# Hybrid RG-LRU and pooling decoder block on eight cores: middle products in unsplit fp32, second sets of banks and tiles, reordered transfers and panels

## What was changed

The gate products, P, G, pool and pp are one unsplit fp32 matmul each; their casts, subtractions and the scaling of panels fall away, and their weights are read from whole panels with a place of their own. The own columns of x arrive as a separate tensor xs, which GpSimd scales by g_mix. Chunks take turns between two sets of four PSUM banks, which gates and projections share, and between two sets of R, I, S and X. VectorE takes all x low halves after chunk 0, and the products of the input gate, from GpSimd. The first chunk's x and weights come as one transfer per k tile; x of chunk 1 is issued ahead of the row tiles. The first four pg panels are cast into places of their own, during down; all low halves of panels are VectorE's. The last norm sums eight squares on TensorE, and the output leaves in five pieces of a layout that the host puts in order.

```diff
-            steps += [("L", 0, 0), ("L", 0, 1), ("stat", 0), ("L", 0, 2), ("L", 0, 3)]
+            steps += [("L", 0, m) for m in range(GROUPS)]
+        elif t == 1:
+            steps += [("L", 1, 0), ("stat", 0), ("L", 1, 1), ("L", 1, 2), ("stat", 1), ("gates", 0, 0), ("gates", 0, 1),
+                      ("L", 1, 3)]
         else:
-            first = [("L", t, 0), ("gates", t - 1, 0), ("L", t, 1), ("L", t, 2), ("stat", t), ("gates", t - 1, 1)]
-            if t == 1:
-                first = [("L", 1, 0), ("L", 1, 1), ("stat", 1), ("gates", 0, 0), ("L", 1, 2), ("gates", 0, 1)]
-            if t == CHUNKS - 1:
-                first = [("L", t, 0), ("gates", t - 1, 0), ("L", t, 1), ("stat", t), ("L", t, 2), ("gates", t - 1, 1)]
-            steps += first + [("L", t, 3)]
+            steps += [("L", t, 0), ("stat", t), ("gates", t - 1, 0), ("L", t, 1), ("L", t, 2), ("gates", t - 1, 1),
+                      ("L", t, 3)]
     steps += [("P", 0), ("gates", CHUNKS - 1, 0)] + [("P", i) for i in range(1, PIECES)] + [("gates", CHUNKS - 1, 1)]
     steps += [("G", i) for i in range(PIECES)]
-    steps += [("pp", m) for m in range(2)] + [("pool", m) for m in range(GROUPS)]
-    steps += [("pp", m) for m in range(2, DT // 2)]
+    steps += [("pool", m) for m in range(GROUPS)] + [("pp", m) for m in range(DT // 2)]
     steps += [("out", half, m) for half in range(2) for m in range(DT)]
...
-    steps += [("pg", m) for m in range(PG_FIRST)] + [("rms", 2)] + [("pg", m) for m in range(PG_FIRST, DT)]
+    steps += [("pg", 0), ("rms", 2)] + [("pg", m) for m in range(1, DT)]
...
+def bank_of(t, m):
+
+    return GROUPS * (t % 2) + m
...
+        u_at = room(max(2 * DT * tile, 4 * 2 * CHUNK * 4 + DT * WINP * 4))
+        X = [[place(f"X{i}{p}", [P, 2, CHUNK], F32, u_at + (2 * i + p) * 2 * CHUNK * 4) for p in range(PAIRS)]
+             for i in range(2)]
...
+        xs = place("xs", [P, DT, WINP], F32, u_at + 4 * 2 * CHUNK * 4)
...
-        R, I, S = ([place(f"{n}{p}", [P, 2, CHUNK], F32, r_at + (2 * i + p) * 2 * CHUNK * 4) for p in range(PAIRS)]
-                   for i, n in enumerate(("R", "I", "S")))
...
+        R, I, S = ([[place(f"{n}{s}{p}", [P, 2, CHUNK], F32, (whi_at, r_at)[s] + (2 * i + p) * 2 * CHUNK * 4)
+                     for p in range(PAIRS)] for s in range(2)] for i, n in enumerate(("R", "I", "S")))
...
+        homes = ([x0 + i * PANEL * 4 for i in range(2 * PIECES)]
+                 + [wlo_at + 2 * PANEL * 4, wlo_at + 3 * PANEL * 4] + [x1 + i * PANEL * 4 for i in range(DT)] + [w0])
+        whole = [place(f"whole{n}", [P, PANEL], F32, o) for n, o in enumerate(homes)]
...
             for k in range(DT):
-                sync.dma_start(xraw[0][:, k, :], x_tiles[:, k, 0:CHUNK]).then_inc(x_first[k], 16)
-                if k == 0:
-                    sync.dma_start(par[:], par_d).then_inc(par_in, 16)
-                sync.dma_start(wl_raw[:, k, :], wl_d[:, k, :]).then_inc(wl_in[k], 16)
+                begin = DT + 2 * k * CHUNK if k else 0
+                sync.dma_start(opening[:, begin:DT + 2 * (k + 1) * CHUNK], first_d[:, begin:DT + 2 * (k + 1) * CHUNK]
+                               ).then_inc(first_in[k], 16)
+            sync.dma_start(par[:], par_d).then_inc(par_in, 16)
+            for i in range(PIECES):
+                x_piece(1, i)
             for j in range(ROWS):
                 row_tile(j)
-            for i in range(PIECES):
-                x_piece(1, i)
-            sync.dma_start(gw_raw[:], gw_d).then_inc(gw_in, 16)
+            sync.dma_start(gw[:], gw_d).then_inc(gw_in, 16)
             for j in range(ROWS, 2 * ROWS):
                 row_tile(j)
...
-            for n in range(RAW_RING):
+                if t == 2:
+                    sync.dma_start(xs[:], x_own).then_inc(xs_in, 16)
+                    whole_panel(AT["pp", 0])
+                    whole_panel(AT["pool",])
+
+            sync.wait_ge(pe_step, STEP["L", LAST - 1, GROUPS - 1])
+            for n in range(AT["pp", 0]):
+                whole_panel(n)
+            for n in range(NATIVE, NATIVE + RAW_RING):
                 panel(n)
-            for n in range(RAW_RING, SCALED):
+            sync.wait_ge(pe_step, STEP["L", LAST, GROUPS - 1])
+            sync.dma_start(p_own[:], p_d).then_inc(p_in, 16)
...
+            for n in range(NATIVE + RAW_RING, len(PANELS)):
...
+            pieces = [(0, 2), (2, 4), (4, 6), (6, 7), (7, 8)]
+            for begin, end in pieces:
+                sync.wait_ge(out_ready, end)
+                sync.dma_start(out_d[:, begin:end, :], OUT[:, begin:end, :]).then_inc(written, 16)
...
+            def projection(t, m, tiles=range(DT)):
+                if t > 1 and tiles[0] == 0:
+
+                    if m < PAIRS:
+                        pe.wait_ge(tanh_done, 2 * PAIRS * (t - 1) - 2 + m + 1)
+                    else:
+                        pe.wait_ge(gates_read, PAIRS * (t - 1))
+                if m == GROUPS - 1:
                     pe.wait_ge(rstd_ready, t + 1)
...
             def row_stat(t):
 
                 pe.wait_ge(row_rstd, t + 1)
-                if t:
-                    pe.wait_ge(z_ready, PAIRS * t)
+                if t == 1:
+                    pe.wait_ge(rstd_ready, 1)
+                elif t > 1:
+                    pe.wait_ge(gates_read, PAIRS * (t - 1))
...
             def gates(t, p):
-                pe.wait_ge(gw_lo_done, 1)
-                pe.wait_ge(xc_lo, PAIRS * t + p + 1)
-                pe.wait_ge(gates_read, PAIRS * t + p)
-                if t == 0:
-                    pe.wait_ge(rstd_ready, 1)
+                pe.wait_ge(gw_in, 16)
+                pe.wait_ge(xc_ready, PAIRS * t + p + 1)
+                pe.wait_ge(z_ready, PAIRS * (t + 1))
+                if p:
+                    pe.wait_ge(gates_read, PAIRS * t + p)
                 for gate in range(2):
                     for j in range(2):
                         w = gate * GROUPS + 2 * p + j
-                        mm = products(ps[:, 4 + 2 * gate + j, :], gw_hi[:, w, :], gw_lo[:, w, :],
-                                      Xhi[p][:, j, :], Xlo[p][:, j, :], True, True)
+                        mm = pe.matmul(ps[:, bank_of(t, 2 * gate + j), :], gw[:, w, :], X[t % 2][p][:, j, :],
+                                       start=True, stop=True)
...
             for i in range(WARM):
-                pe.matmul(ps[:, 7, :], Xhi[0][:, 0, 0:P], Xhi[0][:, 0, :], start=True, stop=True)
-            for k in range(DT - FIRST_LAST):
+                pe.matmul(ps[:, 7, :], warm[:, 0:P], warm[:], start=True, stop=True)
+            pe.wait_ge(x_hi_done, 1)
+            pe.wait_ge(w_begun, 1)
+            for m in range(GROUPS):
+                pe.matmul(ps[:, m, :], wl_hi[:, 0, m * P:(m + 1) * P], xhi[0][:, 0, :], start=True, stop=False)
+            pe.wait_ge(x_first_lo, 1)
+            for m in range(GROUPS):
+                pe.matmul(ps[:, m, :], wl_hi[:, 0, m * P:(m + 1) * P], xlo[0][:, 0, :], start=False, stop=False)
+            pe.wait_ge(wl_lo_done, 1)
+            for m in range(GROUPS):
+                pe.matmul(ps[:, m, :], wl_lo[:, 0, m * P:(m + 1) * P], xhi[0][:, 0, :], start=False, stop=False)
...
-                if m == 1:
-                    row_stat(0)
             projection(1, 0)
+            row_stat(0)
             projection(1, 1)
+            projection(1, 2)
             row_stat(1)
             gates(0, 0)
-            projection(1, 2)
+            projection(1, 3, range(DT - 2))
             gates(0, 1)
-            projection(1, 3)
+            projection(1, 3, range(DT - 2, DT))
             for t in range(2, CHUNKS):
                 projection(t, 0)
+                row_stat(t)
                 gates(t - 1, 0)
                 projection(t, 1)
-                if t == LAST:
-                    row_stat(t)
                 projection(t, 2)
-                if t < LAST:
-                    row_stat(t)
                 gates(t - 1, 1)
                 projection(t, 3)
 
             def by_panel(name, i, first, width):
 
                 n = AT[name, i]
-                pe.wait_ge(*lo_made(n))
+                pe.wait_ge(whole_in[n], 16)
+                pe.wait_ge(xs_scaled, 2 * i + 2)
+                if i == 0 and name == "P":
+                    pe.wait_ge(gates_read, PAIRS * LAST)
                 for m in range(GROUPS):
-                    if i == 0:
-
-                        pe.wait_ge(*((zp_ready, m // 2 + 1) if name == "G" else (z_ready, PAIRS * LAST + m // 2 + 1)))
+                    if i == 0 and name == "G":
+                        pe.wait_ge(zp_ready, m // 2 + 1)
                     for e in range(2):
                         k, w = 2 * i + e, slice(e * LRU + m * P, e * LRU + (m + 1) * P)
-                        mm = products(ps[:, m, 0:width], whi[n % RING][:, w], wlo[n % RING][:, w],
-                                      xhi[LAST % 2][:, k, first:first + width],
```

(310 more changed lines are left out.)

460 lines of the change are left out of this document (195 added, 265 removed).

## What the kernel has to compute

```python
def rms_norm(x, g):
    y = xf * lax.rsqrt(jnp.mean(xf * xf, axis=-1, keepdims=True) + EPS)
    return (y * g.astype(jnp.float32)).astype(x.dtype)
...
def rg_lru(x, w_a, b_a, w_x, b_x, lam):
...
    r = jax.nn.sigmoid(jnp.einsum('bshi,hij->bshj', xh, w_a.astype(jnp.float32)).reshape(bsz, s, D_LRU) + b_a.astype(jnp.float32))
    i = jax.nn.sigmoid(jnp.einsum('bshi,hij->bshj', xh, w_x.astype(jnp.float32)).reshape(bsz, s, D_LRU) + b_x.astype(jnp.float32))
    log_a = -LRU_C * r * jax.nn.softplus(-lam.astype(jnp.float32))
    a = jnp.exp(log_a)
    mult = jnp.sqrt(-jnp.expm1(2.0 * log_a))
    _, h = lax.associative_scan(_lin_rec_combine, (a, mult * (i * xf)), axis=1)
    return h.astype(x.dtype)
...
def reference(x, p, ...):
        u = rms_norm(h, g_mix[i])
        z = u @ w_in[i]
        z_lru = z[..., :D_LRU]
        z_gate = z[..., D_LRU:2 * D_LRU]
        z_pool = z[..., 2 * D_LRU:]
        xc = causal_dwconv(z_lru, w_conv_lru[i], b_conv_lru[i])
        y_lru = rg_lru(xc, w_a[i], b_a[i], w_x[i], b_x[i], lam[i]) * jax.nn.gelu(z_gate)
        y_pool = multiscale_pool(z_pool, w_pool[i], b_pool[i], pool_scale[i])
        h = h + jnp.concatenate([y_lru, y_pool], axis=-1) @ w_out[i]
        v = rms_norm(h, g_ffn[i])
        up = causal_dwconv(v @ w_up[i], w_conv_ffn[i], b_conv_ffn[i])
        gate = up[..., :D_FF]
        val = up[..., D_FF:]
        h = h + (jax.nn.gelu(gate) * val) @ w_down[i]
        q = rms_norm(h, g_ple[i])
        h = h + jax.nn.sigmoid(q @ w_ple_gate[i] + b_ple_gate[i]) * (p[i] @ w_ple_proj[i])
    return rms_norm(h, g_final)
```

## Baseline

| what | value |
|---|---|
| time, median of 3 runs | 488.62 us (486.91 to 489.97) |
| profiled execution, time and span | 488.72 us, 486.9 us (cores 479.3 to 486.9) |
| granted TensorE clock, mean of the cores | 0.935 to 0.952 |
| busy: PE, DVE, ACT, POOL | 423.9, 389.0, 302.0, 130.8 us |
| DVE busy from 0 to 220 us (sum of its windows) | 180.0 us |
| first matmul of L, last matmul of L | 13.5 us, 147.9 us |
| first matmul of P, first of out half 0 | 152.9 us, 207.5 us |
| chain enters the second half of out | 224.7 us |
| last matmul of pg | 472.4 us |
| xlo by GpSimd (8 of 128 by 1024) | 21.5 us busy, 2699 ns each |
| xlo by VectorE (4 of the same size) | 4.8 us busy, 1214 ns each |
| z_halo copies in front of Z (8) | 6.9 us busy, 862 ns each |

### One profiled run, no edit

How to read it: one execution, slowest core, us unless ns; L and a number is a source line. 1 busy time by engine, 2 the same in 40 slices (tenths; PEclk the granted TensorE clock), 3 DMA queues, 4 the chain that set the end, 5 groups by cost and what they waited for, 6 DMA issues and landing times.

```text
span 486.9 us, 7387 instructions; the slowest of 8 cores (479.3 to 486.9 us)
## 1 busy us (share of the span) xinstructions
PE 423.9 (87%) x2894; PEld 394.6 (81%) x2894; DVE 389.0 (80%) x573; ACT 302.0 (62%) x445; POOL 130.8 (27%) x76
## 2 busy tenths in 40 slices
PE   3898996984996975595999999999999999999981
PEld 2776874872785965595999999999999999999980
DVE  1659889899889995798889999988999973553695
ACT  1676895635969569244777766666666454444742
POOL 0008282576475601000000000000000355454421
PEclk9999997999797999597999999999999999999995
DMA  7998845400002462342654555655555556556202
GB/s 135 298 315 280 239 178 172 172 1 0 0 1 56 140 226 76 131 131 63 197 175 160 186 177 195 188 182 202 178 176 176 174 175 215 174 196 183 98 2 86
DMA packets 24851, 74.40 MB, mean 153 GB/s; under 512 B 2416, under 2 KB 4848, under 8 KB 24816
## 3 DMA queue, kind: packets, MB, share of 16 engines
q1 hardware_dynamic: 24816, 73.92, 47.6%
HBM read 72.86 MB, written 1.05 MB: 152 GB/s over the span
## 4 chain that ended last, share of the span: by engine, by line
PE 50%; DVE 25%; POOL 7%; ACT 6%; issue 5%; SPq 4%; DMA 2%; DVEq 0%; ACTq 0%; POOLq 0%
PE ps L441 50%; DVE X L1056 7%; POOL X L940 5%; DVE wlo L1002 4%; DMA I<-x_rows 2%; POOL xlo L928 2%; DVE S L1088 2%; SPq L397 1%; ACT whi L671 1%; SPq L383 1%; SPq L394 1%; DVE Z L1040 1%; DVE Xlo L1070 1%; DVE I L1076 1%; DVE I L1082 1%
## 5 line engine op out<-in xcount | busy, mean ns | idle before, releaser
L1002 DVE TENSOR_TENSOR wlo<-raw,whi 128x1024 fp32r<-128x1024 f32 x83 | 104.0, 1279 | 32.8 <-ACT whi L671 31.7
L441 PE MATMUL ps<-Uhi,whi 128*128 128x258 f32 (+1 forms) x448 | 127.2, 284 | 0.0
L441 PE MATMUL ps<-Uhi,wlo 128*128 128x258 f32 (+1 forms) x448 | 126.4, 282 | 0.0
L441 PE MATMUL ps<-Ulo,whi 128*128 128x258 f32 (+1 forms) x448 | 126.3, 282 | 0.0
L671 ACT ACTIVATE whi<-raw 128x1024 fp32r<-128x1024 f32 x99 | 101.7, 1053 | 31.3 <-PE ps L441 31.1
L919 POOL TENSOR_TENSOR wlo<-raw,whi 128x1024 fp32r<-128x1024 f32 x16 | 39.5, 2468 | 226.6 <-ACT whi L671 226.6
L441 PEld LDWEIGHTS ps<-Ulo,whi 128*128 128x128 f32 x448 | 84.9, 190 | 0.1
L441 PEld LDWEIGHTS ps<-Uhi,whi 128*128 128x128 f32 x448 | 84.6, 189 | 0.1
L441 PEld LDWEIGHTS ps<-Uhi,wlo 128*128 128x128 f32 x448 | 84.4, 188 | 0.0
L441 PE MATMUL ps<-xhi,wl_hi 128*128 128x512 f32 x128 | 53.0, 414 | 15.8 <-DVE wl_lo L1111 6.5
L1056 DVE SCALAR_TENSOR_TENSOR X<-Z,par,X 128x512 f32<-128x512 f32 x48 | 51.2, 1118 | 5.0 <-POOL X L940 5.0
(11 more groups left out here) (170 smaller groups left out, 869.0 us busy)
## 6 DMA issues: line engine op xcount, KB each, us to landing
raw<-panels SPq DMA_DIRECT2D x99, 512.0 KB, 4.2
xraw<-xT SPq DMA_DIRECT2D x12, 512.0 KB, 9.3
rows<-x_rows SPq DMA_DIRECT2D x6, 512.0 KB, 12.7
xraw<-xT SPq DMA_DIRECT2D x8, 256.0 KB, 9.6
wl_raw<-w_l SPq DMA_DIRECT2D x8, 256.0 KB, 10.2
R<-x_rows SPq DMA_DIRECT2D x3, 512.0 KB, 14.2
S<-x_rows SPq DMA_DIRECT2D x3, 512.0 KB, 16.5
H<-xT SPq DMA_DIRECT2D x1, 1032.0 KB, 6.0
```

The lines of the kernel that those rows point to most:

```text
L441: mm = pe.matmul(out, w, x, start=first and i == 0, stop=last and i == 2)
L1002: v.tensor_tensor(wlo[n % RING][:], raw[n % RAW_RING][:], f32(whi[n % RING][:]), ALU.subtract).then_inc(panel_lo_dve, 1)
```

## Expected

VectorE was taken to pace the kernel until the second half of out, TensorE behind it. That half starting at 196 instead of 224.7 us, the tail nearly unchanged, gave 488.6 - 29 = 460 us, range 446 to 474.

## Measured

Change in run time: -8.9%.

The kernel takes 444.18 us (median of four runs, 444.02 to 447.99) against 488.69 us before it: ratio 0.911, 95% interval 0.9054 to 0.9167. The forecast was 460 us with 446 to 474 as its range, so the way was right and the gain, 44.5 us instead of 29, lay beyond the range.

The account below looks back on a forecast made before the run.

Parts of the forecast that it names:

- VectorE paces the kernel ahead of the output projection's second half, and TensorE behind it: Whole kernel: VectorE sets the pace before 224.7 us, TensorE's matmuls behind it, 1080 of them in 129.7 us.
- removed casts and halves less the work taken over give 17 us: VectorE ahead of the second half of out: some 37 us lost, 20 us taken over, net -17 us.
- The taken instructions: Work VectorE takes over: eight x low halves at 1.21 us and eight input gate products at about 1.3 us.
- The panels' halves: VectorE ahead of 224.7 us: it loses ten low halves of panels at 1.28 us each.
- The small copies at the chunks' edges (halo copies): VectorE ahead of 224.7 us: it loses about 7 us of these copies.
- the taps get 5 to 10 us faster without GpSimd's overlap: Convolution: GpSimd's own start and VectorE's overlapping taps (1.12 us average, 0.66 best) run faster, another 5 to 10 us.
- the start gives 3 to 5 us: Kernel's beginning: x of chunk 1 ahead of the rows starts things 3 to 5 us sooner.
- the second half of out starts at 196 us (185 to 205): Output projection: its second half begins between 185 and 205 us, likeliest 196, instead of 224.7.
- the walk through the engines' queues: Walking VectorE and TensorE in order gave the second half of out beginning at 185 to 205 us, likeliest 196.
- unsplit fp32 costs TensorE about 13 us, hidden below VectorE's chain: Gates, P, G, pp and pool add about 13 us of TensorE; its products end near 170 us, below VectorE's chain.
- second sets of banks and of R, I and S remove waits: Chunks: the second set of banks and of R, I, S and X removes waits; no separate size given.
- the tail gains at most 1 us: Behind the last product: the tail stays about 14 us, at most 1 us less.

## Looking back

### Why the prediction was right in its direction and too small in its gain by 16 us

The main cause of the 44.5 us is that VectorE's queue ahead of the output projection's second half got shorter, and that this queue was the pace. That second half began at 224.7 us before and at 180.2 us after, the same 44.5 us. VectorE was busy for 184.6 of the 224.7 us and for 150.9 of the 180.2, so 33.7 us are work that it no longer does, and 18.1 of these are the convolution taps, which ran faster once GpSimd no longer held them up. The other 10.8 us are less idle time on VectorE. TensorE was busy for about as long in both (173.9 and 172.8 us), but idled for 51 us before and for 7.4 after.

Three runs bear on this. Ten subtractions of 1.24 us put back on VectorE, for which TensorE did not wait, cost 13.3 us: what VectorE's queue alone gets longer by, the kernel after gets longer by too. Unsplit gate products alone, in the kernel before, took 12.2 us of subtractions away from VectorE (and nine casts from ScalarE) and gained 9.5 us. And with x low halves and input gate products back on GpSimd, VectorE had 20 us less of its own, but its taps took 24.7 us more, TensorE waited 6.4 us for GpSimd's halves, and the kernel was 11.2 us slower.

**That VectorE paces the kernel ahead of the output projection's second half, and TensorE behind it: right for the kernel before.** Behind it the pace stayed 0.120 us for a matmul. After the change both engines are full from the first P on (TensorE 53.0 and VectorE 51.9 of 53.2 us).

**That removed casts and halves less the work taken over give 17 us: right in size.** VectorE's work fell by 33.7 us, 15.6 without the taps. The taken instructions were priced at 1.21 and 1.3 us and took 1.22 and 1.23 us. The panels' halves gave less than the 12.8 us forecast: 15 ahead of the second half before, 8 after, 9.0 us, as three halves of out panels are now made there that were made later. The small copies at the chunks' edges (halo copies) gave 7.5 us (8.5 to 1.0), and most of that was GpSimd's doing too: four of eight took 0.68 to 2.36 us instead of 0.16 and ended with a GpSimd instruction. Casts and other small instructions gave the rest.

**That the taps get 5 to 10 us faster without GpSimd's overlap: the step that failed by most.** They got 18.1 us faster (51.2 to 33.1 us). The prediction held a mean of 1.12 us against a best of 0.66 us and counted a part of the difference, without a reason for the part. The 0.66 is what one tap adds to the chain of waits; the shortest tap took 0.72 us and the median 0.746. The effect was a standstill and not a partial slowing: one tap took 7.61 us, its own 0.75 and the length of three GpSimd instructions. The whole gap to the undisturbed duration was to be had, about 0.36 us for each of 48 taps, since GpSimd's subtractions and gate products left for good.

**That the start gives 3 to 5 us: slightly too small.** The first product began 5.5 us earlier. With x and weights in separate transfers and chunk 1's x behind the row tiles, as before, the kernel took 5.9 us more, although its first product was only 1.9 us later: so a good part of the term is probably the earlier transfer of chunk 1's x.

**That the second half of out starts at 196 us (185 to 205): too late by 16.** It began at about 180.2. The taps are 8 to 13 us of it and the start 1 to 3. What is left, 0 to 7 us, would be slack that the walk through the engines' queues left in. No run isolates this remainder.

**That unsplit fp32 costs TensorE about 13 us, hidden below VectorE's chain: the price of a product is borne out, and it was hidden only just.** Eight unsplit products of 256 columns in the last norm took 3.47 us, 0.43 each, against 0.12 for one fp32r matmul, 3.6 times. The Trainium skill, page "FP8 and Floating Point Precision", section "TensorE Precision Notes", has true fp32 as four passes; the trace agrees with that to within a tenth, and a split product takes three matmuls. The forecast had TensorE's products end near 170 us, well ahead of VectorE; they ran without a gap of more than 0.2 us from 127.2 to 180.2, so both engines arrived together. What the prediction left out is where TensorE gets time back: its granted clock from P to the second half of out was 0.86 before and 1.00 after, when it no longer idled.

**That second sets of banks and of R, I and S remove waits: no part of the gain.** With their waits put back as if there were one set of each, the kernel took 443.7 us against 444.2, though ScalarE then waited 21.3 us for the scan. A single set of X was not tried.

**That the tail gains at most 1 us: too small.** From the last product of pg to the end it took 14.5 us and takes 11.6.

**What the prediction had no step for: pg panels made ahead.** VectorE and ScalarE take the panels in order, and ahead of the last down tile's H stood one whose transfer landed only at 405.4 us, while the last down product had ended at 402.7. TensorE idled 2.3 us and then ran at a mean granted clock of 0.59 for 4 us. On this core, the slowest, the pg stage took 28.0 us, against 23.3 us on the slowest core of the kernel before; other cores took down to 23.8 us after the change. With that one panel moved behind the tile it took 23.8 us, and the kernel 442.3 us; the intervals of the whole times overlap (0.9023 to 0.9072 against 0.9054 to 0.9167), so this part of the total is small and only its stage is shown.

The gains of single runs do not add up to a sum, since they are taken off different kernels. What adds up is VectorE's account to the second half of out: 18.1 us from the taps, 15.6 from its other work and 10.8 from idle time. Of the idle time, about 5.5 us can be the earlier start; the rest no run isolates.

### What to carry to other kernels

Where two engines are both over 95% busy in a stretch, as here, do not count on either to hide the other's work: price each instruction that leaves the paced queue at its full duration, and test the claim by putting an idle load of the same length back. If one form of instruction has a mean far above its median, look for the longest of them and at what the neighbouring engine ran meanwhile; moving that engine's work onto the held engine can be a gain even though the held engine then does more. In a queue that works in order, put what the next engine waits for ahead of what is only prepared in advance.

### What the runs showed of the hardware

GpSimd's tensor by tensor operations hold VectorE's three-operand instructions for their whole length, not in part, and for several in a row: 7.61 us for a tap whose median is 0.746 us. With x low halves and input gate products back on GpSimd the taps' mean was 1.27 us beside 42.6 us of such GpSimd work, against 0.76 us without it. GpSimd's tensor by scalar instructions, which stayed, cost the taps less: six taps beside the scaling of xs took 4.60 us in the kernel after and 5.74 us in the run with GpSimd's work put back, against 4.06 us for six with GpSimd at rest. Here GpSimd gives way too: four beginnings of the convolution took between 2.17 us and, beside VectorE's work, 6.93 us.

A short idle time can cost TensorE more than itself: on the slowest core 2.3 us of waiting were followed by 4 us at a mean granted clock of 0.59, in which it ran 16 matmuls. Not every wait is followed by a fall: on another core of the same execution, after 1.6 us of waiting at the same place, the clock stayed at 1.00.
